# A 47,000-instruction transformer chain on one core: order of work on ScalarE, TensorE and the DMA queue, and a router product in column strips

## What was changed

- Mixer, ScalarE: in each step, emptying the banks of the xr, gr, ga and gb projections stands ahead of the softmax's exponential and the copy of turned probabilities, not behind them. The gates' sigmoids stay behind.
- Mixer, TensorE: the first projection waits for the first half of the normalized tokens alone, the second for each block of the second half.
- The last two sums of squares that accompany the products of mix, ffn2 and mix2 stand behind the products (at the second and fourth block of the next stage's first product where that product can take them), not the last one only; the context's sums of squares are spread otherwise.
- The context's second pair of transposes goes to banks 6 and 7, and the last two tiles of the modulation are kept ahead of ffn2's last group.
- Router: the logits of four tiles of 128 tokens are made in four column strips of 32 of the array (weights and bias padded with zeros to 32), so that two transposes of 128 x 128 stand for eight of 16 x 128.
- Expert 0's gate weights are asked for ahead of the first eight stored rows and its up weights ahead of the second eight; its down weights wait for the first gather.
- Experts: the first half of the transposes of hid waits for that half alone.

```diff
...
@@ -294,8 +294,11 @@
 LATE_SUM = {"ffn2": ("out_added", "mix"), "lat": ("x_added", "ffn2")}


-def last_sum_pe(k, name):
-    stream_pe(k, name, len(ADDED) - 1)
+AFTER_LAST = (1, 3)
+
+
+def last_sum_pe(k, name, n):
+    stream_pe(k, name, len(ADDED) - 2 + n)


 def first_bank_free(k, name):
@@ -478,8 +481,8 @@
             if first:
                 first_bank_free(k, name)
             for a in range(KC):
-                if first and a == 3:
-                    last_sum_pe(k, name)
+                if first and a in AFTER_LAST:
+                    last_sum_pe(k, name, AFTER_LAST.index(a))
                 if g == 0 and c == 0:
                     T.wait_ge(*s.at("rms_scaled", name, h, a))
                 last = T.matmul(k.bank[4 + n % 2 if g else n][:, :], tile[:, a, c * P:(c + 1) * P],
@@ -543,7 +546,7 @@
                 if g == 0 and i:
                     T.wait_ge(*s.at("x_added", name, i - 1, n))
                 for a in range(cn):
-                    if g == 2 and a == cn // 2 and 4 * i + n:
+                    if g == 2 and a == cn // 2 and 4 * i + n and not (then in LATE_SUM and 4 * i + n == len(ADDED) - 1):
                         stream_pe(k, then, 4 * i + n - 1)
                     last = T.matmul(k.bank[n][:, :], tile[:, a, c * P:(c + 1) * P],
                                     hidden[:, c0 + a, h * HALF:(h + 1) * HALF],
@@ -686,6 +689,9 @@
         times(i, 3, 0, 1, k.u[1])
     V.wait_ge(*s.at("x_back", name))
     for i in range(D // WCOL):
+        if name == "ffn2" and i == D // WCOL - 1:
+            for m in (MOD_TILES - 2, MOD_TILES - 1):
+                keep_modulation(k, m)
         for n, (c, h) in enumerate(PAIRS):
             V.wait_ge(*s.at("down_full", name, i, n))
             x_at = k.xT[:, 2 * i + c, h * HALF:(h + 1) * HALF]
@@ -987,8 +993,7 @@

 def mix_pe(k):
     s, T = k.s, k.pe
-    for h in range(NH):
-        T.wait_ge(*s.at("rms_scaled", "mix", h, KC - 1))
+    T.wait_ge(*s.at("rms_scaled", "mix", 0, KC - 1))

     def scores(i, b):
         if b == 0:
@@ -1044,6 +1049,8 @@
                     last = T.matmul(b[:, n * P:(n + 1) * P], k.hT[:, a, at:at + P], tile[:, a, :], start=a == 0, stop=a == KC - 1)
         else:
             for a in range(KC):
+                if i == 0 and tag == "xr":
+                    T.wait_ge(*s.at("rms_scaled", "mix", 1, a))
                 last = T.matmul(b[:, :], tile[:, a, :], k.hT[:, a, h * HALF:(h + 1) * HALF], start=a == 0, stop=a == KC - 1)
         last.then_inc(*s.up("proj_full", i, tag, h))

@@ -1173,33 +1180,42 @@
             A.wait_ge(*s.at("values_full", i - (b == 0), (b - 1) % NBLK))
         A.activation(k.probT[:, 1, :], k.bank[5][:, 0:KR * KCOL], ACT.Copy).then_inc(*s.up("prob_kept_act", i, b))

+    def keep_first(i, n):
+
+        if n == 0 and i:
+            through(i - 1, "gb", 1, ACT.Sigmoid, k.sgb)
+        if i == KC:
+            return
+        if n == 1:
+            if i == 0:
+                A.wait_ge(*s.at("mix_clear", 0))
+            through(i, "xr", 0, ACT.Copy, k.xr[:, LEFT:LEFT + SEQ], ("convolved", i - 1, 3) if i else None)
+        elif n == 2:
+            through(i, "xr", 1, ACT.Copy, k.xr[:, LEFT:LEFT + SEQ])
+        elif n == 3:
+            through(i, "gr", 0, ACT.Gelu_apprx_tanh, k.outer[:, :], ("lru_made", i - 1) if i else None)
+        elif n == 4:
+            through(i, "gr", 1, ACT.Gelu_apprx_tanh, k.outer[:, :])
+        elif n == 5:
+            outer_gate(i, 0)
+        elif n == 6:
+            outer_gate(i, 1)
+
     for i in range(KC + 1):
         for n in range(len(STEPS14)):
+            keep_first(i, n)
             if i and n < NBLK:
                 raise_(i - 1, n)
             if i and 1 <= n < NBLK + 1:
                 keep_turned(i - 1, n - 1)
-            if n == 0 and i:
-                through(i - 1, "gb", 1, ACT.Sigmoid, k.sgb)
             if i == KC:
                 continue
-            if n == 1:
-                if i == 0:
-                    A.wait_ge(*s.at("mix_clear", 0))
-                through(i, "xr", 0, ACT.Copy, k.xr[:, LEFT:LEFT + SEQ], ("convolved", i - 1, 3) if i else None)
-            elif n == 2:
-                through(i, "xr", 1, ACT.Copy, k.xr[:, LEFT:LEFT + SEQ])
-            elif n == 3:
-                through(i, "gr", 0, ACT.Gelu_apprx_tanh, k.outer[:, :], ("lru_made", i - 1) if i else None)
-            elif n == 4:
-                through(i, "gr", 1, ACT.Gelu_apprx_tanh, k.outer[:, :])
+            if n == 4:
                 gate(i, 0, 0)
             elif n == 5:
-                outer_gate(i, 0)
                 gate(i, 0, 1)
                 decay(i, 0)
             elif n == 6:
-                outer_gate(i, 1)
                 rooted(i, 0)
             elif n == 7:
                 head_cols(i, "q", k.q[:, :], 0)
@@ -1408,13 +1424,14 @@
                 if a == KC // 2 - 1 and use == early:
                     for done in range(use - 1):
                         stream_pe(k, then, done)
-                if a == KC // 2 and use:
+                if a == KC // 2 and use and use < len(ADDED) - 1:
                     stream_pe(k, then, use - 1)
                 last = T.matmul(k.bank[use % OUT_BANKS][:, :], tile[:, a, c * P:(c + 1) * P],
                                 rhs(a, slice(h * HALF, (h + 1) * HALF)), start=a == 0, stop=a == KC - 1)
             last.then_inc(*s.up("out_full", name, j, n))
     if then not in LATE_SUM:
-        stream_pe(k, then, len(ADDED) - 1)
+        last_sum_pe(k, then, 0)
+        last_sum_pe(k, then, 1)


 def product_dve(k, name, scale, then, gain):
@@ -1511,8 +1528,6 @@

 def last_gains_dve(k):
     s, V = k.s, k.dve
-    for m in (MOD_TILES - 2, MOD_TILES - 1):
-        keep_modulation(k, m)
     V.wait_ge(*s.at("mod_kept", MOD_TILES - 1))
     V.tensor_tensor(k.mod[:, 2 * KC:N_MOD, 0], k.mod[:, 2 * KC:N_MOD, 0], col(k, "b_mod_2", 2 * KC, N_MOD - 2 * KC), ALU.add
                     ).then_inc(*s.up("mod_made", 2))
@@ -1603,15 +1618,18 @@

+CONTEXT_SUMS = {4: (0,), 5: (1, 2), 6: (3, 4), 7: (5,)}
+
+
 def context_pe(k):
     s, T = k.s, k.pe
     T.wait_ge(*s.at("ring_in3", "ctx", NCT - 1))
     for n in range(NCT):
         for g in range(2):
             if n:
-                T.wait_ge(*s.at(("turn_kept_dve", "turn_kept_act")[g], "ctx", n - 1))
+                T.wait_ge(*s.at("mod_kept", MOD_TILES - 2 + g))
             for c in range(4):
-                last = T.transpose(k.bank[2 + g][:, c * P:(c + 1) * P], k.cRows[n][:, (4 * g + c) * P:(4 * g + c + 1) * P],
+                last = T.transpose(k.bank[2 + 4 * n + g][:, c * P:(c + 1) * P], k.cRows[n][:, (4 * g + c) * P:(4 * g + c + 1) * P],
                                    k.ident[:, :])
             last.then_inc(*s.up("turned", "ctx", n, g))

...
@@ -1760,10 +1778,11 @@
             if first and n == 0:
                 first_bank_free(k, "lat")
             for a in range(KC):
-                if first and n == 0 and a == 3:
-                    last_sum_pe(k, "lat")
-                if first and n == 1 and a >= 2:
-                    context_sum_pe(k, a - 2)
+                if first and n == 0 and a in AFTER_LAST:
+                    last_sum_pe(k, "lat", AFTER_LAST.index(a))
+                if first and n == 1:
+                    for at in CONTEXT_SUMS.get(a, ()):
+                        context_sum_pe(k, at)
                 if first:
                     T.wait_ge(*(s.at("rms_moved", "lat", n, a) if n < NH else s.at("rms_moved", "ctx", 0, a)))
                 rhs = k.hT[:, a, n * HALF:(n + 1) * HALF] if n < NH else k.cT[:, a, :]
@@ -2682,10 +2701,10 @@
 def route_act(k):
     s, A = k.s, k.act
     t = k.t
-    A.wait_ge(*s.at("router_in", 1))
+    A.wait_ge(*s.at("router_in", HALF_TILES))
     for h in range(NH):
         A.wait_ge(*s.at("logits_full", h))
-        A.activation(k.affT[0:NE, h, :], k.bank[4 + h][0:NE, :], ACT.Identity, bias=k.br[:, :]
+        A.activation(k.affT[:, h, :], k.bank[4 + h][:, 0:P], ACT.Identity, bias=k.br[:, :]
                      ).then_inc(*s.up("logits_kept", h))
     A.wait_ge(*s.at("gcols_made"))
     A.dma_start(k.gate_row.rearrange("(k q) -> k q", q=P), k.gcols[:, :]).then_inc(*s.landed("gate_row_out"))
@@ -2704,11 +2723,16 @@


 def route_sp(k):
+
     s, sp, t = k.s, k.sp, k.t
     sp.wait_ge(k.phase_sem, 4 * k.phase)
-    sp.dma_start(k.wr[:, :, :], t["w_router_2"][0].rearrange("(k q) n -> q k n", q=P)).then_inc(*s.landed("router_in", 0))
-    sp.dma_start(k.br[:, :], t["b_router_2"][0].rearrange("(n a) -> n a", a=1)).then_inc(*s.landed("router_in", 1))
+    sp.dma_start(k.wr[:, :, 0:NE], t["w_router_2"][0].rearrange("(k q) n -> q k n", q=P)).then_inc(*s.landed("router_in", 0))
+    sp.wait_ge(*s.at("bias_clear"))
+    for m in range(HALF_TILES):
+        sp.dma_start(k.br[STRIP * m:STRIP * m + NE, :], t["b_router_2"][0].rearrange("(n a) -> n a", a=1)
+                     ).then_inc(*s.landed("router_in", 1 + m))
     for part, dst in enumerate((k.f_rows, k.sum_rows)):
```

(84 more changed lines are left out.)

## The program it belongs to

```python
def first_block(x, ...):
    x = x + FFN_RES * _swiglu(_rmsnorm(x, norm_ffn1[l]), w_ffn1_gu[l], w_ffn1_down[l])
    h = _rmsnorm(x, norm_mix[l])
    xr, gr, q, k, v, ga, gb = jnp.split(h @ w_in[l], splits, axis=-1)
    xc = _centred_dwconv(xr, conv_w[l], conv_b[l]).astype(jnp.float32)
    ...
    y_lru = ((h_fwd + h_bwd) * jax.nn.gelu(gr.astype(jnp.float32))).astype(x.dtype)
    ...
    y_att = _neighbourhood_attention(q, k, v, rel_pos_bias[l]).astype(x.dtype)
    y = jax.nn.sigmoid(ga) * y_lru + jax.nn.sigmoid(gb) * y_att
    x = x + y @ w_out[l]
    x = x + FFN_RES * _swiglu(_rmsnorm(x, norm_ffn2[l]), w_ffn2_gu[l], w_ffn2_down[l])

def second_block(x, c, ctx, ...):
    ...
    c_in = rms_norm(h_ctx, norm1_g[layer]) * (1.0 + csc1) + csh1
    a_in = rms_norm(h_lat, norm1_g[layer]) * (1.0 + sc1) + sh1
    ...
    h_lat = h_lat + gt1 * mix_out(p_lat, o_lat, ...)
    f_in = rms_norm(h_lat, norm2_g[layer]) * (1.0 + sc2) + sh2
    h_lat = h_lat + gt2 * expert_choice_ffn(f_in, w_router, b_router, w_gate, w_up, w_down)
    return rms_norm(h_lat, final_norm_g)

def expert_choice_ffn(h, w_router, b_router, w_gate, w_up, w_down):
    cap = EC_CAPACITY * N // N_EXPERTS
    aff = jax.nn.softmax((h @ w_router + b_router).astype(jnp.float32), axis=-1)
    gate, idx = lax.top_k(jnp.swapaxes(aff, 1, 2), cap)
    xe = jax.vmap(lambda hb, ib: hb[ib])(h, idx)
    hid = jax.nn.silu(jnp.einsum("becd,edf->becf", xe, w_gate)) * jnp.einsum("becd,edf->becf", xe, w_up)
    ye = jnp.einsum("becf,efd->becd", hid, w_down) * gate[..., None].astype(h.dtype)
    ...
```

## Where the time went without the edit

| | |
|---|---|
| time, median of 3 | 4787.05 us (4785.33 to 4788.53) |
| the profiled execution's own time | 4787.99 us |
| its span in the trace | 4786.7 us |
| PE busy | 4564.6 us (95%) |
| DVE busy | 1694.5 us (35%) |
| ACT busy | 1025.9 us (21%) |
| POOL busy | 512.3 us (11%) |
| DMA | 452.20 MB, mean 94 GB/s |
| granted clock of TensorE, mean | 0.981 |

### One profiled run, no edit

How to read it: one execution, slowest core, us unless ns; L and a number is a source line. 1 busy time by engine, 2 the same in 40 slices (tenths; PEclk the granted TensorE clock), 3 DMA queues, 4 the chain that set the end, 5 groups by cost and what they waited for, 6 DMA issues and landing times. The chain is left out here.

```text
span 4786.7 us, 46990 instructions
## 1 busy us (share of the span) xinstructions
PE 4564.6 (95%) x18870; PEld 2353.5 (49%) x18870; DVE 1694.5 (35%) x3054; ACT 1025.9 (21%) x1809; POOL 512.3 (11%) x524
## 2 busy tenths in 40 slices
PE   9999999899999999999999999999999996999996
PEld 4444444345545445444444444554688843444443
DVE  4333200245445454425545201452177715000001
ACT  2000000144444444310000000332323303000001
POOL 0000000023222223200000000100043300000000
PEclk9999999999999999999999999999999997999998
DMA  4111210211111110112222210122111105888886
GB/s 133 43 42 43 82 42 31 50 40 38 38 39 38 36 41 23 31 70 88 88 88 88 98 45 24 58 71 71 36 55 55 55 18 225 287 318 315 303 312 219
DMA packets 335224, 452.20 MB, mean 94 GB/s; under 512 B 61617, under 2 KB 263071, under 8 KB 334497
## 3 DMA queue, kind: packets, MB, share of 16 engines
q1 hardware_dynamic: 328944, 427.18, 26.4%
q0 software_dynamic: 4752, 17.30, 1.4%
q10 hardware_dynamic: 1312, 4.72, 0.2%
HBM read 403.00 MB, written 41.95 MB: 93 GB/s over the span
## 5 line engine op out<-in xcount | busy, mean ns | idle before, releaser
L1047 PE MATMUL bank<-hT,ring 128*128 128x512 f32 x1536 | 684.1, 600 | 45.8 <-ACT stdev L1133 18.0
L548 PE MATMUL bank<-ffn_hidden,ring 128*128 128x512 f32 x1408 | 611.8, 593 | 2.7 <-DVE ffn_hidden L623 2.7
L525 PE MATMUL bank<-xT,ring 128*128 128x512 f32 x1280 | 562.4, 592 | 0.0
L1047 PEld LDWEIGHTS bank<-hT,ring 128*128 128x128 f32 x1536 | 289.4, 192 | 400.6 <-issue 342.4
L548 PEld LDWEIGHTS bank<-ffn_hidden,ring 128*128 128x128 f32 x1408 | 267.9, 191 | 339.9 <-issue 336.3
L525 PE MATMUL bank<-hT,ring 128*128 128x512 f32 x960 | 430.1, 594 | 0.0
L525 PEld LDWEIGHTS bank<-xT,ring 128*128 128x128 f32 x1280 | 243.2, 190 | 306.1 <-issue 294.9
L525 PEld LDWEIGHTS bank<-hT,ring 128*128 128x128 f32 x960 | 180.9, 190 | 220.0 <-issue 217.9
L692 DVE SCALAR_TENSOR_TENSOR xT<-bank,xT 128x512 f32<-128x512 f32 x32 | 22.1, 691 | 591.7 <-PE bank L548 591.7
L2889 PE MATMUL bank<-ring,xeT 128*128 128x512 f32 x512 | 227.3, 598 | 0.7 <-ACT xeT L2925 0.7
L324 ACT ACTIVATE squares<-xT 128x512 f32<-128x512 f32 x64 | 40.3, 629 | 870.7 <-DVE xT L692 655.5
(11 more groups left out here) (430 smaller groups left out, 5760.6 us busy)
## 6 DMA issues: line engine op xcount, KB each, us to landing
ring<-in_w_gate SPq DMA_DIRECT2D x64, 1024.0 KB, 12.1
more<-in_w_up SPq DMA_DIRECT2D x64, 1024.0 KB, 10.8
more<-in_w_down SPq DMA_DIRECT2D x64, 1024.0 KB, 4.9
ring<-in_w_ffn_gu SPq DMA_DIRECT2D x44, 1024.0 KB, 5.2
ring<-in_w_in SPq DMA_DIRECT2D x76, 512.0 KB, 3.8
ring<-in_w_mod SPq DMA_DIRECT2D x24, 1024.0 KB, 5.5
ring<-in_w_ffn_down SPq DMA_DIRECT2D x16, 1024.0 KB, 5.0
x_kept<-xT SPq DMA_DIRECT2D x2, 4096.0 KB
```

Of the source, the lines that this page charges most:

```text
L525: last = T.matmul(banks[BANK_OF_PRODUCT[m]][:, :], rows[:, a, :], tokens[:, a, :], start=a == 0, stop=a == HK - 1)
L548: last = T.matmul(k.bank[n][:, :], tile[:, a, c * P:(c + 1) * P], hidden[:, c0 + a, h * HALF:(h + 1) * HALF], start=c0 + a == 0, stop=c0 + ...
L1047: last = T.matmul(b[:, :], tile[:, a, :], k.hT[:, a, h * HALF:(h + 1) * HALF], start=a == 0, stop=a == KC - 1)
```

## Measured

The edit saved 1.7% of the run time.

The changed kernel takes 4703.29 us (median of 4 runs, 4700.60 to 4704.94) against 4786.49 us before (4785.33 to 4788.53): a ratio of 0.9825, 95% interval 0.9808 to 0.9842.

What follows compares the result with a forecast made beforehand. The prediction took TensorE, busy for 95% of the span, to bound the kernel, with gains only from its waits and the serial router stretch: 28 + 6 + 10 + 6 + 4 + 6 = 60 us, giving 4727 us, range 4705 to 4753.

Steps and rivals of the forecast that it cites:

- 28 us for the mixer: Mixer rounds: emptying ga and gr banks first returns 28 of 35 us of TensorE's waits, a few lost to function changes.
- 10 us for the sums of squares and the context's transposes: Waits for squares, 18.8 us in six: the 4.65 us before mix2's last product goes, others shrink; 10 us in all.
- 7 us for the router's strips: Router's product, 15.18 us: four strips at once cut it to what VectorE's scaling allows, about 7 us less.
- less 1 for the bias transfers: Router: three more bias transfers give back 1 us of the strips' gain, leaving 6 us in the sum.
- 6 us at the first projection: Mixer's first projection, waiting 10.7 us for both halves: the first half's product fits into the gap, 6 us back.
- 4 us at the first gather: Gather that TensorE awaits for 10.10 us, competing with 12 MB of weights: down weights behind it, about 4 us less.
- 6 us for the split wait in the experts: Fifteen experts: splitting the wait for hid takes back most of 7.5 us, counted as 6 us.
- The way to a slower time (4807 us): Early emptying delays softmax and attention chain, stores hold up transposes before experts: net 20 us lost; chance of slower 0.03.

## Looking back

### Why the kernel is 83 us faster, and why the forecast of 60 was too small

**The main cause.** Of the 83.2 us, 45.8 are made by moving two instructions of ScalarE in each round of the mixer. In steps 4 and 5 of a round's 14 (numbered from 0) it emptied the PSUM bank of the gr projection's second half and of the ga projection's first half only after the softmax's exponential, which itself waited for VectorE's row maxima, and a copy; TensorE needed those banks for its next projections. With all the emptying put back behind the softmax, and everything else of the change kept, the kernel took 4749.05 us against 4703.29. With the two moves alone in the kernel before, it took 4740.05 us against 4785.85. Both differences are 45.8 us. With those two moves kept and the other five undone, it took 4702.72 us, so the other five are worth nothing that shows.

One round shows the mechanism. Before, ScalarE in step 4:

```profile
1056.19 0.62 ACT L1167 ACTIVATE mix_prob<-mix_prob,mix_stat 128x384 f32<-128x384 f32 x1 [4.71 <-DVE mix_stat L1310]
...
1057.41 0.47 ACT L1174 ACTIVATE mix_probT<-bank 128x384 f32<-128x384 f32 x1
1057.89 1.28 ACT L1127 ACT_TABLE_LOAD   x1
1059.18 0.60 ACT L1127 ACTIVATE mix_outer<-bank 128x512 f32<-128x512 f32 x1
```

and TensorE, which starts its next projection when that ends (1.28 of the 2.45 us that it sits idle are ScalarE's table load at 1057.89, which stood on the path too):

```profile
1055.51 1.88 PE L1063 MATMUL bank<-mix_xc,mix_wgate 128*128 128x512 f32 x4
1059.84 7.13 PE L1047 MATMUL bank<-hT,ring 128*128 128x512 f32 x16 [2.45 <-ACT mix_outer L1127]
```

After, ScalarE in the same step empties the bank 3.3 us before the exponential, whose own wait for VectorE has shrunk to 1.44 us because the emptying fits into it. The table load for the emptying now comes while ScalarE waits for the bank. TensorE goes from one group to the next without a gap:

```profile
1045.97 0.60 ACT L1134 ACTIVATE mix_outer<-bank 128x512 f32<-128x512 f32 x1 [3.09 <-PE bank L1054]
1046.59 1.28 ACT L1174 ACT_TABLE_LOAD   x1
1049.31 0.62 ACT L1174 ACTIVATE mix_prob<-mix_prob,mix_stat 128x384 f32<-128x384 f32 x1 [1.44 <-DVE mix_stat L1326]
```

```profile
1048.62 1.88 PE L1070 MATMUL bank<-mix_xc,mix_wgate 128*128 128x512 f32 x4
1050.34 7.03 PE L1054 MATMUL bank<-hT,ring 128*128 128x512 f32 x16
```

**The step that failed: 28 us for the mixer, measured 45.8.** The forecast took 28 of the 35 us that TensorE waited there and gave the rest back. The waits were read rightly (18.0 and 17.1 us in the table of waits), and the reason for them too. Two things were wrong in the size.

- The forecast gave back 7 of the 35 us for one or two additional function changes of ScalarE per round, each a load of another table. There are none on balance: the mixer's lines have 154 table loads of 1.28 us before (37, 31, 24, 23, 16, 15 and 8 by line) and 152 after (43, 31, 23, 23, 16, 8 and 8), and ScalarE's busy time is 1025.9 us before and 1026.5 after. Nor does one of them make TensorE wait after the change: both waits went to zero.
- A gap costs more than the idle time that the table of waits shows. An undisturbed round took 133.90 us before (from 995.76 to 1129.66 us, between the first root waits of two rounds) and 128.35 after: 5.55 us, where the two gaps are 2.45 + 2.57 = 5.02. The rest is the restart: groups that follow each other without a gap overlap by 0.16 us in the records, and the 16 matmuls take 7.13 us after a gap and 7.03 without. Then, behind four of the fourteen gaps (two in each of seven rounds), the granted clock fell to half, and the 16 matmuls took 8.83 us (three times) and 8.56 instead of 7.13: 6.5 us. Together 7 x 5.55 + 6.5 = 45.4 us, against 45.8 measured. One of the four, in the kernel before:

```profile
1327.64 8.83 PE L1047 MATMUL bank<-hT,ring 128*128 128x512 f32 x16 [2.45 <-ACT mix_outer L1127]
```

So the 35 us of waits were a lower bound, not an upper one. The forecast took a discount where a surcharge was due.

**10 us for the sums of squares and the context's transposes: too small as well.** With the last but one sum put back into the products of mix, ffn2 and mix2 the kernel took 13.5 us more, without touching the context's transposes. The reason is in part the same. Before, TensorE idled 6.31 us ahead of the last but one sum in ffn2's last down product and then ran that sum and part of the six matmuls behind it at a granted clock of 0.50 (from 2990.7 to 2994 us); ahead of mix2's it was the same with 4.65 us. In the trace ffn2's down stage is 9.2 us shorter, and mix2's product up to the norm's root 7.8; of ffn2's share 2.89 us come back as a wait in the next product. The waits for squares fell from 18.8 to 9.1 us in all. Two of those left, 3.58 and 1.45 us at the end of ffn1, the change leaves as they were. The context's transposes lost their wait of 3.7 us, read from the trace alone.

**7 us for the router's strips, less 1 for the bias transfers: right in kind, near in size.** The strips make the logits of four tiles of tokens side by side in four column strips of the array. With one undivided product and one bias transfer again, the kernel took 9.2 us more. In its trace 7.6 us more lie between the root of the router's norm and the transpose of the chosen tokens; what else differs lies in stretches that this does not touch. From before to after that stretch became 7.3 us shorter. The four strips work at the same time. A window of the changed kernel (us, PE busy, PEld, DVE, ACT and POOL busy, PEclk, DMA share, GB/s) has 57 matmuls of 128 columns in 3 us at a granted clock of 0.50, 0.053 us each:

```profile
3902.70:3905.70 3.00, 2.97 (x57) 3.00 (x61) 2.96 (x6) 1.89 (x3) 0.00 (x0) 0.50 0.95 296
```

The undivided product, in the kernel with the strips undone, needed 0.42 us for 512 columns at full clock:

```profile
3912.00:3919.60 7.60, 7.60 (x18) 1.55 (x16) 0.00 (x0) 0.68 (x1) 0.00 (x0) 1.00 0.33 132
```

That would be 0.105 us for 128 columns, and 0.21 at half clock: a factor of four. The Trainium skill (TensorEngine Tiling (Array Packing), Theoretical Speedup) gives up to 4x where the small dimension is 32 or less; this trace agrees, for float32 and at 4.0. The bias transfers did cost about the microsecond forecast: TensorE waits 3.96 us for the last of them instead of 2.98.

**6 us at the first projection, 4 us at the first gather: about right.** The wait for the normalized tokens fell from 10.7 to 5.2 us. The stretch from the top-k's transposes to expert 0 is 3.2 us shorter, and the wait for the gathered rows 6.94 us instead of 10.10. Both are from the traces; neither was undone alone.

**6 us for the split wait in the experts: wrong, nothing was gained that shows.** TensorE waited 7.5 us in all for the gated hidden rows of fifteen experts, and most of that was to go with a wait for each half. With one wait for both halves again the kernel took 4703.55 us. Behind the wait for VectorE's second half of hid lay another, for ScalarE to empty the bank that the gathered rows were transposed into, and it ends only a tenth of a microsecond earlier: the gap is 0.40 us instead of 0.48 to 0.51 in each expert. In the table of waits only the one that came last is named.

```profile
4083.24 1.12 PE L2920 MATMUL bank<-ident,hid 128*128 128x128 f32 x8 [0.40 <-ACT xeT L2965]
```

In the sum these 6 us too many cancelled part of what the other terms were too small by.

**The way to a slower time (4807 us) did not come.** It had the early emptying delay the softmax and the stores hold up the transposes. The exponentials of the softmax wait for VectorE in both kernels (332.7 us in all before, 102.4 after), and the emptying lies in that wait. The stores were held up in fact (13.34 us of waiting for rows_out), but the last row transposes ended 6.25 us before the top-k.

Taken together: 45.8 + 13.5 + 9.2 us by runs, 5.5 (first projection), 3.2 (gather) and 3.7 (context) by the traces are 80.9 of 83.2 us, or 79.3 with 7.6 for the strips. The remaining 2 to 4 us are not assigned. They are within the spread of the changed kernel's single runs (4.3 us).

### What to carry to other kernels

Where the busiest engine waits for another to empty a bank, look at what stands ahead of the emptying in that engine's list: if it is an instruction that itself waits for a third engine, move the emptying into that wait, and the table load that it needs with it. Only the places count at which the busiest engine waits (here two of seven); here the gaps in full were a lower bound of the gain (35 us of 45.8), and what the matmuls behind each gap took longer than the same group elsewhere made up the rest. Before a wait is counted as gained, look for the event that ends next at the same instruction: a wait of 0.48 us hid one of 0.40.

### What the runs showed of the hardware

- The same gap can cost 2.7 or 4.4 us (2.45 of idle time, 0.16 of lost overlap, and 16 matmuls in 7.13 or 8.83 us instead of 7.03). After 2.45 us of idle time the next 16 matmuls took 7.13 us in some rounds and 8.83 in others of the same execution, and in the changed kernel with the emptying put back, which has the same gaps, the second round was hit already (at 1187.64 us, where the kernel before still took 7.13 at 1193.74). The granted clock in such a stretch, in the windows of the kernel before (us, PE busy, PEld, DVE, ACT and POOL busy, PEclk, DMA share, GB/s), is 0.50, and 1.00 behind the same gap in another round:

```profile
1329.00:1331.00 2.00, 2.00 (x3) 0.67 (x2) 0.00 (x0) 1.98 (x3) 0.00 (x0) 0.50 0.49 99
1463.00:1466.00 3.00, 2.76 (x7) 1.33 (x8) 0.43 (x1) 2.95 (x5) 0.21 (x1) 1.00 0.31 63
```

  The Trainium skill (TensorE: Matmul & The Clock Gate, Part 1: The HAM clock gate) names two levels for this gate, 1.2 and 2.4 GHz, and none between them; these windows, at 0.50 and 1.00, agree.
- A table load on ScalarE takes 1.28 us, and the function that needs it starts at once behind it (load at 1057.89, ACTIVATE at 1059.18 us). The Trainium skill (ScalarE: Activation LUTs, What ACT_TABLE_LOAD costs) puts 1283 ns on the load, which agrees, and about 1380 ns more on a drain, which is not to be seen here: the load starts 0.01 us after the copy ahead of it ended. The measurement decides.
